# A table that moves 167 steps of two mixer layers, and a later place for the conditioning rows

## The diff under test

A table `MOVED` names steps of each mixer layer's list and the step ahead of which each group is put; `mixer_steps` builds the old list (`steps_by_need`), takes the named steps out and puts them back there. Beside it, the bias addition of the conditioning rows (`ada_rows_in`) goes behind `add_f` in the first two of the three feed-forward stages; in the third it goes, with the terms made from it, behind the first product of `add_f`.

```diff
+MOVED = (
+    (
+        ((("sums", 0, "abs"), ("sums", 0, "logs"), ("sums", 0, "scan")), ("round", ("f", "s0"))),
...
+        ((("quarter", ("g", "s0"), 3),), ("step", 0, 5)),
...
+        ((("take", 1, 4), ("decay", 1, 5), ("weights", 1, 2)), ("step", 1, 4)),
...
+    ),
+    (
...
+        ((("values", 0, 1),), ("step", 4, 3)),
...
+        ((("scores", 1, 3),), ("products", 4, 5)),
...
+        ((("quarter", ("g", 1), 2), ("scores", 2, 2)), ("step", 5, 1)),
...
+        ((("weights", 1, 2),), ("step", 5, 2)),
...
+        ((("values", 1, 4), ("operands", 5, 5)), ("step", 5, 4)),
...
+        ((("scores", 3, 11),), ("step", 6, 4)),
...
+        ((("values", 2, 10),), ("step", 6, 5)),
...
+        ((("products", 7, 1),), ("quarter", ("q", 5), 1)),
...
+        ((("scores", 4, 5),), ("step", 7, 5)),
...
+    ),
+)
+
 def mixer_steps(layer):
+    steps = steps_by_need(layer)
+    for some, _ in MOVED[layer]:
+        for step in some:
+            steps.remove(step)
+    for some, ahead_of in MOVED[layer]:
+        at = steps.index(ahead_of) if ahead_of else len(steps)
+        steps[at:at] = some
+    return steps
+
+def steps_by_need(layer):
...
@@ add_f
                     own(dve.scalar_tensor_tensor(t, fo[:, k, :], gain(k), r, ALU.mult, ALU.mult))
                     if k and name != "ada":
                         x_low(k - 1, gain_of(name, *at))
+                    if k == 0 and name == "ada":
+                        ada_terms()
                     give(dve.tensor_tensor(hc[:, k, 0:SEQ], hc[:, k, 0:SEQ], t, ALU.add), h_ready, "h")
...
+            def ada_rows_in():
+                get(p2d, "p2d")
+                m = 4 * (c.at("ada group") - 4)
+                own(dve.tensor_tensor(ada_all[:, m:m + 16, :], ps[:, 7, 0:32].rearrange("p (m s) -> p m s", s=2),
+                                      col("bada", m, 16).unsqueeze(2).to_broadcast([P, 16, 2]), ALU.add))
             def ada_terms():
+                ada_rows_in()
...
@@ ffn_phase
-                if has_ada(layer, i):
-                    get(p2d, "p2d")
-                    m = 4 * (c.at("ada group") - 4)
-                    own(dve.tensor_tensor(ada_all[:, m:m + 16, :], ps[:, 7, 0:32].rearrange("p (m s) -> p m s", s=2),
-                                          col("bada", m, 16).unsqueeze(2).to_broadcast([P, 16, 2]), ALU.add))
-                if (layer, i) == ADA_FFNS[-1]:
-                    ada_terms()
                 add_f(norm_gain(layer, 4 * i + 1), *X_AFTER[layer, i])
+                if has_ada(layer, i) and (layer, i) != ADA_FFNS[-1]:
+                    ada_rows_in()
@@ sums
                 if stage == "abs":
+                    if w % 4 == 0:
+                        dve.wait_ge(h_stored, 16 * (layer + 1))
```

More of the change, by code:

```diff
@@ L385, in scan_ticks @@
     return [t for t in ticks if t] + [[("rms", hp)], [("turn", hp)], [("out", hp)]]
-def mixer_steps(layer):
+MOVED = (
+    (
+        ((("sums", 0, "abs"), ("sums", 0, "logs"), ("sums", 0, "scan")), ("round", ("f", "s0"))),
+        ((("operands", 0, 0),), ("scores", 0, 2)),
+        ((("quarter", ("g", 0), 0),), ("shift", 0)),
+        ((("quarter", ("g", 0), 1),), ("quarter", ("g", 0), 2)),
+        ((("rows", 0),), ("quarter", ("g", 0), 3)),
+        ((("rope", ("q", 1)),), ("operands", 0, 3)),
+        ((("values", 0, 0),), ("operands", 0, 4)),
+        ((("weights", 0, 2),), ("decay", 0, 5)),
+        ((("sums", 1, "abs"),), ("products", 0, 5)),
+        ((("table", "diff"),), ("take", 0, 5)),
+        ((("quarter", ("g", "s0"), 3),), ("step", 0, 5)),
+        ((("table_in", "diff"),), ("quarter", ("q", 2), 1)),
+        ((("operands", 1, 0),), ("weights", 0, 5)),
+        ((("round", ("g", "s0")),), ("values", 0, 4)),
+        ((("rope", ("q", 2)),), ("decay", 1, 1)),
+        ((("values", 0, 5),), ("products", 1, 1)),
+        ((("update", 1, 1),), ("shift", 1)),
+        ((("values", 0, 7), ("end", 0), ("operands", 1, 3)), ("math", 1)),
+        ((("quarter", ("k", 2), 2),), ("dist", 1, 5)),
+        ((("weights", 1, 0),), ("weights", 1, 1)),
+        ((("quarter", ("g", 1), 1),), ("quarter", ("g", 1), 2)),
+        ((("take", 1, 4), ("decay", 1, 5), ("weights", 1, 2)), ("step", 1, 4)),
+        ((("update", 1, 5), ("rms", 0), ("quarter", ("q", 3), 2)), ("turn", 0)),
+        ((("rope", ("q", 3)), ("values", 1, 3)), ("out", 0)),
+        ((("quarter", ("v", 2), 0),), ("quarter", ("v", 2), 1)),
+        ((("values", 1, 6),), ("values", 1, 7)),
+        ((("exps", 3, 5), ("sums", 2, "exp")), ("operands", 2, 0)),
+        ((("values", 2, 6),), ("products", 2, 0)),
+        ((("operands", 2, 2),), ("step", 2, 1)),
+        ((("scores", 3, 8),), ("round", ("b", "s1"))),
+        ((("weights", 2, 9),), ("quarter", ("q", 4), 1)),
+        ((("sums", 3, "abs"),), ("scores", 3, 11)),
+        ((("quarter", ("k", 4), 0),), ("quarter", ("k", 4), 1)),
+        ((("dist", 3, 1),), ("scores", 3, 13)),
+        ((("weights", 2, 15),), ("quarter", ("k", 4), 3)),
+        ((("operands", 3, 0), ("sums", 3, "exp")), ("quarter", ("v", 3), 1)),
+        ((("values", 2, 15), ("quarter", ("v", 3), 2)), ("take", 3, 0)),
+        ((("rope", ("k", 4)), ("keep", 2)), ("decay", 3, 1)),
+        ((("dist", 3, 3),), ("operands", 3, 1)),
+        ((("products", 3, 1),), ("weights", 3, 1)),
+        ((("end", 2), ("operands", 3, 2), ("y", 2)), ("step", 3, 1)),
+        ((("values", 3, 10),), ("weights", 3, 11)),
+        ((("round", ("g", 3)),), ("values", 3, 13)),
+        ((("quarter", ("v", 4), 0),), ("shift", 4)),
+        ((("math", 4),), ("values", 3, 15)),
+        ((("exps", 5, 0),), ("scores", 5, 1)),
+        ((("weights", 4, 3),), ("quarter", ("m", 0), 0)),
+        ((("quarter", ("m", 0), 1),), ("values", 4, 2)),
+        ((("quarter", ("m", 1), 0),), ("quarter", ("m", 1), 1)),
+        ((("scores", 5, 5),), ("values", 4, 5)),
+        ((("round", ("m", 2)),), ("scores", 5, 6)),
+        ((("quarter", ("m", 3), 3),), ("values", 4, 7)),
+        ((("values", 5, 0),), ("quarter", ("g", 5), 1)),
+        ((("weights", 5, 3),), ("quarter", ("m", 4), 1)),
+        ((("weights", 5, 5),), ("weights", 5, 6)),
+        ((("values", 5, 7), ("end", 5)), ("quarter", ("m", 7), 0)),
+    ),
+    (
+        ((("finish", ("k", 0)),), ("quarter", ("f", "s0"), 1)),
+        ((("sums", 4, "logs"),), ("sums", 4, "more")),
+        ((("dist", 4, 0), ("sums", 4, "scan")), ("round", ("v", 0))),
+        ((("sums", 4, "keys"),), ("sums", 4, "exp")),
+        ((("step", 4, 0), ("update", 4, 0)), ("scores", 0, 5)),
+        ((("dist", 4, 3),), ("exps", 0, 5)),
+        ((("dist", 4, 4),), ("quarter", ("g", 0), 2)),
+        ((("decay", 4, 3),), ("weights", 0, 0)),
+        ((("operands", 4, 3),), ("update", 4, 2)),
+        ((("weights", 0, 1),), ("dist", 4, 5)),
+        ((("values", 0, 1),), ("step", 4, 3)),
+        ((("operands", 4, 5),), ("update", 4, 4)),
+        ((("scores", 1, 3),), ("products", 4, 5)),
+        ((("table", "diff"),), ("take", 4, 5)),
+        ((("sums", 5, "abs"),), ("update", 4, 5)),
+        ((("dist", 5, 0),), ("exps", 1, 3)),
+        ((("weights", 0, 3),), ("sums", 5, "logs")),
+        ((("quarter", ("q", 2), 2),), ("scores", 1, 4)),
+        ((("values", 0, 4), ("weights", 0, 5)), ("sums", 5, "exp")),
+        ((("round", ("q", 2)),), ("scores", 1, 5)),
+        ((("math", 1),), ("decay", 5, 0)),
+        ((("dist", 5, 2),), ("operands", 5, 1)),
+        ((("quarter", ("k", 2), 2), ("rope", ("q", 2))), ("rows", 1)),
+        ((("round", ("k", 2)), ("products", 5, 1), ("values", 0, 5)), ("weights", 1, 0)),
+        ((("quarter", ("g", 1), 0),), ("decay", 5, 2)),
+        ((("quarter", ("g", 1), 2), ("scores", 2, 2)), ("step", 5, 1)),
+        ((("values", 1, 1),), ("update", 5, 1)),
+        ((("weights", 1, 2),), ("step", 5, 2)),
+        ((("dist", 5, 5),), ("update", 5, 2)),
+        ((("quarter", ("q", 3), 2),), ("decay", 5, 4)),
+        ((("values", 1, 3),), ("scores", 2, 7)),
+        ((("quarter", ("q", 3), 3),), ("exps", 2, 7)),
+        ((("rope", ("q", 3)),), ("quarter", ("k", 3), 0)),
+        ((("values", 1, 4), ("operands", 5, 5)), ("step", 5, 4)),
+        ((("weights", 1, 5),), ("quarter", ("k", 3), 3)),
+        ((("math", 2),), ("values", 1, 5)),
+        ((("values", 2, 5),), ("quarter", ("b", "s1"), 0)),
+        ((("weights", 2, 6),), ("quarter", ("b", "s1"), 3)),
+        ((("products", 6, 1), ("take", 6, 1), ("quarter", ("q", 4), 1), ("decay", 6, 2)), ("scores", 3, 7)),
+        ((("table_in", "window"), ("quarter", ("q", 4), 3)), ("weights", 2, 8)),
+        ((("update", 6, 1), ("round", ("q", 4)), ("operands", 6, 2)), ("scores", 3, 8)),
+        ((("weights", 2, 9),), ("decay", 6, 4)),
+        ((("scores", 3, 10),), ("quarter", ("k", 4), 0)),
+        ((("scores", 3, 11),), ("step", 6, 4)),
+        ((("weights", 2, 11),), ("math", 3)),
+        ((("values", 2, 10),), ("step", 6, 5)),
+        ((("rows", 3),), ("quarter", ("v", 3), 1)),
```

(33 more changed lines are left out.)

## The program it belongs to

```python
def mixer_layer(x, cx, ...):                  # twice, after first_block
    shift, scale, gate = conditioning from c, w_ada, b_ada
    h = modulated x and cx
    y_a = hgrn2_mixer(...)                    # gated scan, forward and backward
    y_b = global_gqa(...)                     # dense attention
    y_c = diff_attention(...)                 # two softmaxes, one subtracted
    y_d = window_gqa(...)                     # banded attention with a sink
    y = concat(y_a, y_b, y_c, y_d) * silu(g)
    return layer_norm(alpha * x + gate * (y @ w_out), ln_g, ln_b), same for cx

def gla_chunk_scan(q, k, v, logf, s0):        # S_t = diag(f_t) S_{t-1} + k_t^T v_t ; o_t = q_t S_t
    def step(s, xs): ...                      # chunk after chunk
        return s_new, o_inter + o_intra
```

## The kernel as it stood

| What | Before |
|---|---|
| time, median of 3 runs | 3385.09 us (3379.82 to 3388.61) |
| the profiled execution: its own time, its span | 3387.63 us, 3385.8 us |
| TensorE busy, whole span | 3175.8 us (94%) |
| VectorE, ScalarE, GpSimd busy | 42%, 34%, 42% |
| chain that ended last, by engine | PE 82%, DVE 10%, ACT 4%, issue 3%, POOL 1% |
| TensorE busy, granted clock, 1800 to 2000 us | 200.00 us, 1.00 |
| the same, 2200 to 2300 us (first mixer layer) | 84.63 us, 0.87 |
| the same, 2900 to 3000 us (second mixer layer) | 81.54 us, 0.85 |

### Profiler output for the unedited kernel

The page is one execution under the profiler, slowest core; times in us unless marked ns, Lnnn a source line. Parts: engine busy times, 40 slices in busy tenths (PEclk is TensorE's granted clock), DMA queues, the critical chain, the costliest instruction groups (busy, mean ns, idle before and its releaser), DMA issues.

```text
span 3385.8 us, 55096 instructions
## 1 busy us (share of the span) xinstructions
PE 3175.8 (94%) x20656; PEld 2402.2 (71%) x20656; DVE 1430.8 (42%) x2928; ACT 1155.6 (34%) x1978; POOL 1407.4 (42%) x2232
## 2 busy tenths in 40 slices
PE   8999999999999999999999999888989888789888
PEld 6888777787787786777687787765666667556555
DVE  3222554222532225444422225564464345554644
ACT  3222333122422223111322225444444335445544
POOL 4555564454554454333255454441342224233323
PEclk9999999999999999999999999989989999889989
DMA  4222222323323332111123332100100212001011
GB/s 149 94 99 93 87 87 81 140 100 136 107 104 136 124 112 75 57 63 57 56 100 136 126 114 102 33 27 20 39 27 21 75 44 75 26 26 38 33 47 61
DMA packets 74360, 264.76 MB, mean 78 GB/s; under 512 B 7856, under 2 KB 9136, under 8 KB 73904
## 3 DMA queue, kind: packets, MB, share of 16 engines
q1 hardware_dynamic: 69584, 246.02, 20.4%
q10 hardware_dynamic: 4576, 15.98, 1.3%
HBM read 252.53 MB, written 7.34 MB: 77 GB/s over the span
## 4 chain that ended last, share of the span: by engine, by line
PE 82%; DVE 10%; ACT 4%; issue 3%; POOL 1%; DMA 0%; DVEq 0%; ACTq 0%; SPq 0%; POOLq 0%
PE ps L1455 28%; PE ps L1484 18%; PE ps L1460 14%; PE ps L1448 3%; PE ps L1983 3%; PE ps L1956 2%; PE ps L2006 2%; PE ps L1558 1%; DVE tb L2666 1%; PE ps L1850 1%; PE ps L1789 1%; PE ps L2036 1%; DVE tb L2300 1%; PE ps L1539 1%; ACT tb L1349 1%
## 5 line engine op out<-in xcount | busy, mean ns | idle before, releaser
L950 POOL TENSOR_TENSOR wl<-raw,wh 128x256 fp32r<-128x256 f32 x1640 | 1212.9, 772 | 1757.3 <-ACT wh L1054 1134.7
L1076 ACT ACTIVATE wh<-raw 128x1024 fp32r<-128x1024 f32 x224 | 237.9, 1062 | 976.0 <-PE ps L1460 833.5
L1455 PE MATMUL ps<-xh,wh 128*128 128x512 f32 x1392 | 542.4, 390 | 2.0 <-ACT pr L1155 2.0
L1455 PE MATMUL ps<-xl,wh 128*128 128x512 f32 x1392 | 541.6, 389 | 0.0
L1460 PE MATMUL ps<-xh,wl 128*128 128x512 f32 x1392 | 344.2, 389 | 1.6 <-POOL wl L950 1.6
L1054 ACT ACTIVATE wh<-raw 128x1024 fp32r<-128x1024 f32 x186 | 196.9, 1059 | 428.6 <-PE ps L1484 248.5
L1455 PEld LDWEIGHTS ps<-xh,wh 128*128 128x128 f32 x1392 | 261.3, 188 | 59.6 <-issue 5.0
L1460 PEld LDWEIGHTS ps<-xh,wl 128*128 128x128 f32 x1392 | 261.1, 188 | 56.9 <-POOL wl L950 2.9
L1455 PEld LDWEIGHTS ps<-xl,wh 128*128 128x128 f32 x1392 | 261.4, 188 | 53.9
L1455 PE MATMUL ps<-ah,wh 128*128 128x512 f32 x748 | 296.2, 396 | 0.8 <-DVE al L2287 0.8
L1455 PE MATMUL ps<-al,wh 128*128 128x512 f32 x748 | 291.6, 390 | 0.0
(11 more groups left out here) (372 smaller groups left out, 4890.5 us busy)
## 6 DMA issues: line engine op xcount, KB each, us to landing
raw<-wts_dram SPq DMA_DIRECT2D x458, 512.0 KB, 3.5
spilled_dram<-hc ACTq DMA_DIRECT2D x1, 3072.0 KB, 8.7
hc<-spilled_dram ACTq DMA_DIRECT2D x1, 3072.0 KB, 11.7
tb<-tab_dram ACTq DMA_DIRECT2D x5, 512.0 KB, 3.6
spilled_dram<-hc ACTq DMA_DIRECT2D x1, 2048.0 KB, 7.6
hc<-spilled_dram ACTq DMA_DIRECT2D x1, 2048.0 KB, 8.6
out_dram<-hc SPq DMA_DIRECT2D x8, 256.0 KB, 2.1
hc<-x_dram SPq DMA_DIRECT2D x7, 256.0 KB, 6.7
```

The lines of the kernel that those rows point to most:

```text
L950: ins = pool.tensor_tensor(wl[:, n % SPLIT, piece], raw[:, LOADED[n] % RAW, piece], wh[:, n % SPLIT, piece].bitcast(F32), ALU.subtract)
L1076: act.activation(wh[:, n % SPLIT, :], raw[:, at % RAW, :], ACT.Copy).then_inc(hi_done, 1)
L1455: pe.matmul(out_, wh[:, s, k * P:(k + 1) * P], x_(k, at), start=first, stop=False)
```

## Expected

TensorE, doing its list in order, was taken to set the end in the two mixer layers; 14 (scan waits) + 6 (scores and small waits) + 7 (conditioning rows) = 27 us gave 3358 us, between 3328 and 3390 us 8 times in 10.

## Measured

The kernel now needs 2.4% less time.

The changed kernel takes 3301.49 us (3300.27 to 3302.78, 4 runs) against 3382.45 us (3377.3 to 3388.61) of the kernel before, run beside it: a ratio of 0.9763, 95% interval 0.9751 to 0.9774, so 81 us or 2.4% faster. The forecast was 3358 us with a range down to 3328 us. The direction was right, the size three times too small.

What follows compares the result with a forecast made beforehand.

Steps and rivals of the forecast that it cites:

- TensorE's waits set the end in the mixer layers: Both mixer layers: TensorE works its list in order and stands at unready steps; the change only shortens or makes waits.
- The scan's waits for VectorE: Both mixer layers: independent TensorE units put ahead of waiting scan steps save a good half of 26 us, 14 us.
- The scores and the many small waits: Mixer layers: of the scores' 8.2 us wait for exponentials and many small waits beside it, another 6 us saved.
- three scan rows: Scan waits in the mixer layers: 11.8 us and 5.7 us for products, 8.7 us for the products' operands.
- The sum: Whole kernel: 14 + 6 + 7 = 27 us saved, giving 3358 us, 0.8% faster.
- The conditioning rows: Ends of three feed-forward stages: 0.75 us saved in the third, 3.2 us each in the earlier two, some 7 us.
- The way to a slower kernel: Moved VectorE steps hold up scores' copies and scan's takes; 26 us of waits return doubled, about 3404 us; slower: 0.15.

## Looking back

### Why the prediction was right in direction and three times too small

The main cause of the measured 81 us is that the new order of steps lets TensorE wait less in the two mixer layers, and that in the second layer its clock then stays up. In the profiled executions the two layers lost 50.8 us of idle time (126.1 to 75.3 us) and 30.5 us of busy time for the same matmuls, 26.7 us of them in the second layer. That the busy time there hangs on the idle time was shown in one execution: with 21.6 us of idle time put back into the second layer's new order, its busy time came back by 20.6 us and the granted clock fell from 0.98 to 0.93.

- **TensorE's waits set the end in the mixer layers, and the table can only shorten or make waits.** Right. The work is the same, the two layers shrank by 24.2 and 57.1 us, and the layer norm between them stayed at 47.4 us. The gain of the second layer is its own: with only that layer's steps moved, its stretch took 501.3 us instead of 556.4 us and the kernel 3336.3 us instead of 3384.0 us.
- **The scan's waits for VectorE lose a good half, 14 of 26 us.** Right in size: these three rows went from 26.2 to 11.2 us, by 15 us. The mechanism, independent work put ahead of a waiting scan step, is not the whole cause where it was tested, in the second layer, so the agreement in size is partly luck. With only those of the second layer's moves that touch a scan step, its stretch lost 24 us, but the idle time ahead of scan steps fell by just 2.2 us and that ahead of other steps by 9.0 us; the moves that touch none took 4.2 us from ahead of the scan steps. All of the layer's moves together took 9.2 us.
- **The scores and the many small waits give another 6 us.** This is the term that was mis-sized. All idle time outside the three scan rows fell by 35.8 us (50.8 less 15.0). Rows of up to nine us each, for weights, quarters of projections, turnings and scores, held most of TensorE's idle time: 85.5 of 125.2 us stood ahead of steps that aren't the scan's, and 52.2 us stand there now. The second layer's moves that touch no scan step, made alone, brought 23 us there, about as much as the 24 us of those that do.
- **The sum counted idle time and nothing else.** This is the step that failed outright. The table ahead of the forecast showed 84.63 us busy at a clock of 0.87 and 81.54 us at 0.85 in two of these 100 us, and the sum made nothing of it. The busy time of the same matmuls fell by 26.7 us in the second layer and by 3.8 us in the first. The Trainium skill says, in the page TensorE: Matmul & The Clock Gate, in the section on the HAM clock gate, that the lower clock is the engine's state by default and that activity releases it to the higher one of 1.2 and 2.4 GHz. The traces agree: 0.98 with 28.3 us of idle time in the layer, 0.93 with 49.8 us.
- **The conditioning rows give 7 us, 0.75 in the third stage and 3.2 in each of the earlier two.** Right in the sum, 7.5 us, but not in its parts: 2.4, 3.6 and 1.5 us. The 3.6 us and the 1.5 us hold 1.3 and 0.7 us because the turning matmuls themselves ran slower before, 4.89 against 3.63 us in the second stage and 4.37 against 3.64 us in the third. Without that, the two earlier stages gave 2.4 us each and the third 0.8 us, 5.5 us in all; that the sum met the forecast is partly luck.
- **The way to a slower kernel, waits that come back doubled elsewhere.** It did not come. In the first layer a new wait of 2.9 us came, for a square that ScalarE had not made yet, but the sum of TensorE's idle time fell in both layers, from 67.4 to 47.1 and from 58.7 to 28.3 us.

The terms for the profiled executions: 15.0 (scan rows) + 35.8 (all other idle time of the two layers) + 30.5 (faster matmuls there) + 7.5 (conditioning rows) = 88.8 us; 2.6 us came back in parts of the first block that the change doesn't touch, which leaves the 86.2 us between the two spans.

What stays open: why the first layer, with 20.4 us of idle time less, got only 3.8 us from its clock, which rose only from 0.94 to 0.95. Its remaining 47.1 us of idle time are nearly as much as the second layer had with its idle time put back. In four executions with its old order it was busy for 614.0 to 626.6 us, in two with the new one for 613.2 and 614.0 us, so the 3.8 us lie within what differs between executions. No run put idle time into it or took more out, and idle time was put into the second layer in one execution only. The first layer's moves were not run alone either; their share is read from the two traces and from the 35 us between the kernel with only the second layer's moves and the full change, which hold the 7 us of the conditioning rows too.

### What to carry to other kernels

Where one engine walks a common list in order, price a reordering by all of that engine's idle time in the stage, not by the longest rows of its waits: here the steps outside the scan held twice as much idle time as the scan's. Then look at the granted clock of the same stretch; where it is under 1, a part of the busy time can go away along with the waits, in this kernel's second layer 0.9 us for each us of waiting and in its first nothing clear of what differs between executions. To test such a link, put idle time back into the fast order at the old places and compare the busy time of the same matmuls, best in several executions.

### What the runs showed of the hardware

In the new order with idle time put back, the clock fell without a long wait ahead of it: 13.7 us at half clock followed ten us, at a mean clock of 0.84, in which TensorE was busy for 8.75 us and no wait was longer than 1.3 us. And the clock isn't the same in each execution. Four kernels that have the same list in the first mixer layer stood idle there for 65.7 to 67.7 us, yet were busy for 614.0 to 626.6 us and took 679.7 to 692.4 us. A difference of less than some 13 us in the busy time of one execution is therefore no finding by itself: that holds for the 3.8 us of the first layer, and for the 13.4 and 11.5 us by which half of the second layer's moves cut its busy time. The 20.6 and 26.7 us of the second layer lie beyond it.
